# Feed-forward stage: weight sums in place and on VectorE, products in another order, two PSUM banks per read

## What was changed

GpSimd keeps the low parts of the weights of the first four products, the first weight sum, and takes over four differences on the residual; from then on VectorE makes the low parts and sums of the weights. The sums are written over the raw weights, so the four separate buffers for them are gone and the loads of the next unit wait on other steps. The seven products are ordered and signed anew, the operand sums with them, and ScalarE reads the fourth product (index 3) instead of the fifth. PSUM is declared as four tensors of two banks, and one instruction reads both banks of a tile (528 columns for 264). The second half of a product's reads is issued in the loop turn of the next product. Three squares of the hidden layer run on ScalarE as two passes (Relu, Square), where two of them were one VectorE pass. The first and the last product are ordered anew, and the next-to-last product is added to two parts of the result. The diff, cut to its core:

```diff
-ps = [ctx.enter_context(nc.psum_tensor(f"ps{i}", [P, 512], F32)) for i in range(8)]
+ps_two = [ctx.enter_context(nc.psum_tensor(f"ps{i}", [P, 1024], F32)) for i in range(4)]
+ps = [ps_two[i // 2][:, (i % 2) * 512:(i % 2 + 1) * 512] for i in range(8)]
...
-O_SUM = [lain(f"o_sum{k}", at_) for k, at_ in enumerate(o_lo)]
...
+W_FROM = (W11, W12, W2, W22, W2, W22, W12)
...
-ACT_READS = (0, 1, 4)
+PAIRS = SLOTS // 2
+ACT_READS = (0, 1, 3)
+BEGINS, GOES_ON = (0, 2, 4, 5), (1, 3, 6)
...
-    return (0, 2, 4, 6, 1, 3, 5, 7) if n == NG - 1 else tuple(range(SLOTS))
+    return {0: (0, 4, 2, 6, 1, 3, 5, 7), NG - 1: (0, 2, 4, 6, 1, 3, 5, 7)}.get(n, tuple(range(SLOTS)))
...
+def tile_of(ap, k):
...
+    return ap[:, k, :].rearrange("p (s t) -> p s t", s=2)
...
+def banks_of(k):
...
+    return ps_two[k][:, :].rearrange("p (s t) -> p s t", s=2)[:, :, 0:TQ]
...
-            for k, p in ((0, 3), (1, 3), (6, 5), (7, 5), (2, 6), (3, 6), (4, 6), (5, 6)):
-                q.wait_ge(sem("w_lo"), 2 * ((u_ - 1) * PRODUCTS + p) + k % 2 + 1)
+            for k, p in ((0, 0), (1, 0), (6, 5), (7, 5), (4, 4), (5, 4), (2, 6), (3, 6)):
...
-            h, p = 2 * n + q, n % PRODUCTS
...
+            h = 2 * n + q
             pool.wait_ge(sem("w_hi"), h + 1)
-            pool.tensor_tensor(O_LO[h % 4], src[q] if src else O_SUM[h % 4], O_HI[h % 4], ALU.subtract).then_inc(sem("w_lo"), 1)
...
-        def weight_sum(n, q):
...
-                pool.tensor_tensor(W2[q], W2[q], W22[q], ALU.add).then_inc(sem("w_sum"), 1)
...
-                pool.tensor_tensor(W2[q], W2[q], W11[q], ALU.subtract).then_inc(sem("w_sum"), 1)
-                return
...
-            if p == 3:
-                pool.tensor_tensor(O_SUM[h % 4], W2[q], W11[q], ALU.add).then_inc(sem("w_sum"), 1)
...
-        for n in range(NG):
+            pool.tensor_tensor(O_LO[h % 4], W_FROM[n][q], O_HI[h % 4], ALU.subtract).then_inc(sem("w_lo0"), 1)
+
+        for n in range(2):
             for q in range(2):
                 weight_low(n, q)
-                if n % PRODUCTS in (1, 2, 4, 5):
-                    weight_sum(n + 1, q)
+        for q in range(2):
+            for k in (4 + q, 6 + q):
+                pool.wait_ge(sem(f"rw{k}"), 16)
+            pool.tensor_tensor(W2[q], W2[q], W22[q], ALU.add).then_inc(sem("w_sum0"), 1)
+        for n in range(2, POOLED):
+            for q in range(2):
+                weight_low(n, q)
...
+        for i in range(2):
+            for q in range(2):
+                x_, d = pair(x_parts[2 - i], q), pair(x_parts[3], q)
+                pool.tensor_tensor(x_, x_, d, ALU.subtract).then_inc(sem("x_diff"), 1)
...
-            if at_ == 0:
-                if n < 2:
-                    pe.wait_ge(sem("h_lo"), KT + 4 * (n + 1))
-                else:
-                    pe.wait_ge(sem("m_lo"), 2 * (n - 1))
-            if at_ == 0 or order(n)[at_ - 1] // 4 < slot // 4:
-                pe.wait_ge(sem("w_lo"), h + 1)
+            if n == 0 and at_ in (0, 4):
+                pe.wait_ge(sem("h_lo"), 4 if at_ == 0 else KT + 4)
+            if n == 1 and at_ == 0:
+                pe.wait_ge(sem("h_lo"), 2 * KT)
+            if all(before // 4 != slot // 4 for before in order(n)[0:at_]):
+                pe.wait_ge(*low_done(h))
...
-                pe.wait_ge(*read_done(n - 1, slot))
+                pe.wait_ge(*read_done(n - 1, slot // 2))
...
+                if n > 1 and at_ == 0 and k in (0, 2):
+                    pe.wait_ge(sem("m_lo"), 2 * (n - 2) + k // 2 + 1)
...
-                begins, over = k == 0 and p in (0, 2, 3, 5), p in (1, 4, 6)
+                begins, over = k == 0 and (p in BEGINS or n == NG - 1), p in GOES_ON and n < NG - 1
...
-            dst = hid_parts[{0: 3, 1: 0, 4: 2}[p]]
-            act.activation(turn_of(dst, slot), ps[slot][:, 0:TQ], ACT.Relu if p == 1 else ACT.Copy).then_inc(sem("act_read"), 1)
...
+            act.activation(tile_of(dst, k), banks_of(k), ACT.Relu if p == 1 else ACT.Copy).then_inc(sem("act_read"), 1)
...
+        def relu_square(c, done):
+            relus[0] += 1
+            act.activation(c, c, ACT.Relu).then_inc(sem("relu"), 1)
+            act.wait_ge(sem("relu"), relus[0])
+            act.activation(c, c, ACT.Square).then_inc(done, 1)
...
+        def c12_square(n, q):
+            act.wait_ge(sem("dve_read"), read_count(n, 2 * q + 1))
+            relu_square(pair(hid_parts[1], q), sem("c12"))
...
+        for n in range(NG - 1):
+            p, after, ahead = n % PRODUCTS, n and read_by_act(n - 1), n + 2 < NG
...
+            if n:
+                weight_high(n + 1, 0)
...
+            if n == 0:
...
+            weight_high(n + 1, 1)
...
+            if up_unit(n) and p == 6:
+                c21_square(n, 0)
+                c21_square(n, 1)
+            if not up_unit(n) and p == 0:
+                c12_square(n - 1, 1)
+            if ahead:
+                operand_high(n + 2, 0)
+                operand_high(n + 2, 1)
+            if not up_unit(n) and p == 0:
+                c22_square(n - 1, 0)
+                c22_square(n - 1, 1)
+            if read_by_act(n):
+                hidden_read(n, 0)
+                hidden_read(n, 1)
+            if up_unit(n) and p == 6:
+                c12_square(n, 0)

...
-        def to_basis(n, q, part_):
-            u_ = n // PRODUCTS
...
-                    dve.wait_ge(sem("n_h"), 2 * NB * KT)
...
-                    dve.wait_ge(sem("c22"), 2 * (u_ // 2) + q + 1)
...
-                dve.tensor_tensor(b, d, b, ALU.subtract).then_inc(sem("v_basis"), 1)
...
-                dve.tensor_tensor(b, b, a, ALU.add).then_inc(sem("basis_ready"), 1)
...
-        def operand_sum(n, q):
+        def operand_sums(n):
...
+            for at_ in range(sums_of(n)):
+                for q in range(2):
+                    a, b, c, d = (pair(x_, q) for x_ in basis(n))
+                    v = pair(V_SUM[n % 3], q)
...
+                    if p == 2 and own_basis(n):
...
+                            dve.wait_ge(sem("c11"), 2 * (u_ // 2) + q + 1)
+                            dve.wait_ge(sem("c12"), 2 * (u_ // 2) + q + 1)
+                        out, left, right, op = b, a, b, ALU.subtract
+                    elif p == 2:
+                        out, left, right, op = v, b, d, ALU.subtract
...
+                        out, left, right, op = b, b, d, ALU.add
...
+                        out, left, right, op = v, c, b, ALU.subtract
...
+                        out, left, right, op = v, b, a, ALU.subtract
+                    dve.tensor_tensor(out, left, right, op).then_inc(sem("m_sum2"), 1)
...
-        def accumulate(dst, n, slot, op):
...
-            dve.tensor_tensor(x_, x_, ps[slot][:, 0:TQ], op).then_inc(sem("dve_read"), 1)
...
+        def weight_low(n, q):
+            h = 2 * n + q
+            dve.wait_ge(sem("w_hi"), h + 1)
+            dve.tensor_tensor(O_LO[h % 4], W_FROM[n % PRODUCTS][q], O_HI[h % 4], ALU.subtract).then_inc(sem("w_lo"), 1)
...
+        def weight_sum(u_, p, q):
+            if p == 2:
+                for k in (4 + q, 6 + q):
+                    dve.wait_ge(sem(f"rw{k}"), 16 * (u_ + 1))
+                out, left, right, op = W2[q], W2[q], W22[q], ALU.add
...
+                out, left, right, op = W2[q], W2[q], W11[q], ALU.subtract
...
+                out, left, right, op = W22[q], W2[q], W22[q], ALU.subtract
...
+                out, left, right, op = W12[q], W12[q], W2[q], ALU.subtract
+            dve.tensor_tensor(out, left, right, op).then_inc(sem("w_sum"), 1)
...
+        def read(n, k):
...
+            dve.wait_ge(sem("slot_done"), pair_done(n, k))
...
             if up_unit(n):
+                x_ = tile_of(hid_parts[3], k)
...
                 if p < 6:
-                    accumulate(hid_parts[3], n, slot, ALU.add if p == 2 else ALU.subtract)
+                    dve.tensor_tensor(x_, x_, banks_of(k), ALU.add if p == 4 else ALU.subtract).then_inc(sem("dve_read"), 1)
...
+            if n == NG - 2:
+                dve.wait_ge(sem("f_x"), 2 * (k // 2) + 2)
+                x_ = tile_of(x_parts[3], k)
+                dve.tensor_tensor(x_, x_, banks_of(k), ALU.subtract).then_inc(sem("x22_read"), 1)
+                x_ = tile_of(x_parts[2], k)
+                dve.tensor_tensor(x_, x_, banks_of(k), ALU.subtract).then_inc(sem("dve_read"), 1)
+                return
+            x_ = tile_of(x_parts[(3, 0, 3, 2, 3, 3, 1)[p]], k)
+            dve.tensor_tensor(x_, x_, banks_of(k), ALU.subtract if p in (2, 5) else ALU.add).then_inc(sem("dve_read"), 1)
...
+        for n in range(NG - 2):
+            u_, p = divmod(n, PRODUCTS)
+            if n and not read_by_act(n - 1):
+                read(n - 1, 2)
+                read(n - 1, 3)
+            if up_unit(n) and p == 6:
+                c21_sum(n, 0)
+                c21_sum(n, 1)
+            if n + 1 >= POOLED:
+                weight_low(n + 1, 0)
+                weight_low(n + 1, 1)
+            operand_sums(n + 2)
+            if not read_by_act(n):
```

(186 more changed lines are left out.)

101 lines of the change are left out of this document (30 added, 71 removed).

## What the kernel has to compute

```python
def rmsnorm(x, g):
    xf = x.astype(jnp.float32)
    y = xf * lax.rsqrt(jnp.mean(xf * xf, axis=-1, keepdims=True) + EPS)
    return (y * g.astype(jnp.float32)).astype(x.dtype)
...
    hf = rmsnorm(x, p['norm_ff']) @ p['w_ff1']
    x = x + jnp.square(jax.nn.relu(hf)) @ p['w_ff2']
...
    y_prompt = rmsnorm(xp, norm_final)
...
    y_sample = rmsnorm(xs, norm_final)
```

## Baseline

| what | us |
|---|---|
| median of three runs (lowest, highest) | 1741.57 (1738.95, 1743.17) |
| the profiled execution's own time | 1741.16 |
| its span in the profile | 1739.4 |
| feed-forward stage in the trace, first to last matmul of the products | 1006.5 to about 1722 |
| VectorE busy in 1006.4 to 1722.0 | 647.1 |
| GpSimd busy in 1006.4 to 1722.0 | 599.3 |
| ScalarE busy in 1006.4 to 1722.0 | 289.7 |

### Profiler output for the unedited kernel

How to read it: one execution, slowest core, us unless ns; L and a number is a source line. 1 busy time by engine, 2 the same in 40 slices (tenths; PEclk the granted TensorE clock), 3 DMA queues, 4 the chain that set the end, 5 groups by cost and what they waited for, 6 DMA issues and landing times. The chain is left out here.

```text
span 1739.4 us, 37076 instructions
## 1 busy us (share of the span) xinstructions
PE 1630.8 (94%) x15862; PEld 1478.0 (85%) x15862; DVE 1224.1 (70%) x1765; ACT 653.7 (38%) x1193; POOL 792.3 (46%) x367
## 2 busy tenths in 40 slices
PE   8999989999899998999999979989999998999895
PEld 5666679999888996599986568989999998999894
DVE  7655576731465655745533699996899689968998
ACT  4443645311333332212243343334533443354332
POOL 1010213332212210433000159699969996999691
PEclk9999999999899998999999999999999999999998
DMA  4110011111323204501060101111111111111102
GB/s 152 55 38 25 25 41 38 43 49 35 66 46 67 45 15 174 212 13 49 25 258 9 49 1 49 50 37 62 49 49 38 61 52 46 38 62 61 38 1 100
DMA packets 53299, 100.92 MB, mean 58 GB/s; under 512 B 7856, under 2 KB 34848, under 8 KB 52880
## 3 DMA queue, kind: packets, MB, share of 16 engines
q1 hardware_dynamic: 52032, 96.25, 17.5%
q0 software_dynamic: 1104, 2.32, 0.5%
HBM read 90.38 MB, written 7.58 MB: 56 GB/s over the span
## 5 line engine op out<-in xcount | busy, mean ns | idle before, releaser
L2147 PE MATMUL ps<-v_hi,o_hi 128*128 128x264 f32 x1792 | 517.5, 289 | 39.1 <-issue 20.6
L2148 PE MATMUL ps<-v_lo,o_hi 128*128 128x264 f32 x1792 | 513.4, 287 | 0.0
L2149 PE MATMUL ps<-v_hi,o_lo 128*128 128x264 f32 x1792 | 512.9, 286 | 0.0
L2147 PEld LDWEIGHTS ps<-v_hi,o_hi 128*128 128x128 f32 x1792 | 341.7, 191 | 44.0 <-issue 22.7
L2148 PEld LDWEIGHTS ps<-v_lo,o_hi 128*128 128x128 f32 x1792 | 342.0, 191 | 0.2
L2149 PEld LDWEIGHTS ps<-v_hi,o_lo 128*128 128x128 f32 x1792 | 341.9, 191 | 0.0
L1893 POOL TENSOR_TENSOR o_lo<-regW,o_hi 128x1024 fp32r<-128x1024 f32 x24 | 66.1, 2767 | 228.1 <-ACT o_hi L2320 228.1
L451 PE MATMUL ps<-regH,regW 128*128 128x352 f32 x528 | 164.0, 465 | 4.0 <-DVE regH L857 3.8
L1893 POOL TENSOR_TENSOR o_lo<-o_sum,o_hi 128x1024 fp32r<-128x1024 f32 x48 | 153.5, 3212 | 0.0
L451 PEld LDWEIGHTS ps<-regH,regW 128*128 128x128 f32 x528 | 99.2, 191 | 60.2 <-issue 6.5
L409 POOL TENSOR_TENSOR more_ra<-regW,cst 128x1024 fp32r<-128x1024 f32 x16 | 31.8, 1990 | 224.6 <-PE ps L445 138.2
(11 more groups left out here) (500 smaller groups left out, 3582.7 us busy)
## 6 DMA issues: line engine op xcount, KB each, us to landing
raw<-w_ff_in SPq DMA_DIRECT2D x32, 512.0 KB, 4.3
regW<-w_in_in SPq DMA_DIRECT2D x27, 512.0 KB, 3.4
regW<-w_ff_in SPq DMA_DIRECT2D x24, 512.0 KB, 3.4
regA<-xT_in SPq DMA_DIRECT2D x6, 1408.0 KB, 15.3
regA<-scr SPq DMA_DIRECT2D x48, 96.0 KB, 3.6
feat<-cv_in SPq DMA_DIRECT2D x8, 512.0 KB, 15.0
regH<-ck_in SPq DMA_DIRECT2D x8, 512.0 KB, 8.3
ext<-w_ff_in SPq DMA_DIRECT2D x8, 512.0 KB, 3.4
```

The costliest lines, as they stand in the source:

```text
L2147: pe.matmul(bank, hi, x_hi, start=begins, stop=False, skip_group_check=over)
L2148: pe.matmul(bank, hi, x_lo, start=False, stop=False, skip_group_check=over)
L2149: ins = pe.matmul(bank, lo, x_hi, start=False, stop=(k == 3), skip_group_check=over)
```

## Forecast, written ahead of the run

The prediction took TensorE to bound the stage nearly everywhere, with only its gaps to win: 31 us at the turns, 9 at the start and 5 at the end, 45 us in all, 1741.6 to 1696 us, range 1686 to 1712.

## Measured

Change in run time: -2.8%.

The kernel went from 1742.37 us (median of four runs, 1738.95 to 1744.22) to 1694.02 us (1686.11 to 1696.69): ratio 0.9717, 95% interval 0.968 to 0.9755. The profiled execution of the changed kernel took 1686.11 us, span 1684.3 us.

What follows compares the result with a forecast made beforehand.

Steps and rivals of the forecast that it cites:

- The number of matmuls and their pace stay, only gaps can be won: Whole stage: TensorE bounds it nearly everywhere, 101 matmuls start in 12 us at full pace; the change can win only gaps.
- About 31 us from the stops at the four turns: Four down units, before the third product: TensorE stops and then runs at a lower clock; all 31 us expected back.
- The stop is a chain on VectorE, squared block, two passes for the operand sum, high part, low part: Before a down unit's third product: this chain causes the stop, each VectorE pass over 3 us beside GpSimd.
- Silencing GpSimd speeds up VectorE: Down units: VectorE passes slowed beside GpSimd drop to 1.2 us each, so VectorE's 22 more passes per unit stay hidden.
- the predicted 72 us: VectorE's estimated work in a down unit, with reads of about 0.6 us, against 82 us of matmuls: close, but hidden.
- 9 us at the start of the stage: Up to 1078 us about 16 us are lost; 9 expected back, since GpSimd still disturbs VectorE there.
- 5 us at the end: End of the stage: the 5.7 us wait should shrink, winning 5 us.
- The sum, 45 us: Whole kernel: 31 at the turns, 9 at the start and 5 at the end, taking 1741.6 to 1696 us.
- The way to the slower side, VectorE's passes staying near 2.4 us: Down units: with GpSimd silent, VectorE would still need some 125 us each, ending the kernel near 2000 us; slower 0.03.

## Looking back

### Why the prediction was right, and where its reason was not

The main cause of the gain: at each of the four turns from an up unit to its down unit, TensorE stopped for GpSimd's low parts of the weights. In the trace of the kernel before, GpSimd made seven passes there without a gap, 23 us in all, and TensorE restarted 0.09 us after the last. The passes were that long because VectorE and GpSimd, working at the same time, slowed each other: GpSimd's took about 3.4 us where they take 2.4 us alone, VectorE's 3.1 us where they take 1.25 us alone. Of the 46.6 us that the stage lost, 32.5 us lie from the start of the eighth product (the first of the second unit) to the start of the last, 593.3 to 560.8 us, and there the gaps are gone: every product takes 11.64 to 11.71 us. Either half of the change does most of this alone. With the old order kept and only the weight work moved to VectorE that stretch took 566.5 us; with the new order and the weight work left on GpSimd it took 563.5 us, although there the two engines still slowed each other. The two gains do not add up, since both remove the same stops.

**The number of matmuls and their pace stay, only gaps can be won: right.** 560.8 us for 48 products is 11.68 us each, what undisturbed products took before.

**About 31 us from the stops at the four turns: right in size.** It was 32.5 us.

**The stop is a chain on VectorE, squared block, two passes for the operand sum, high part, low part: this step failed.** It took the wait booked as "issue" for VectorE's. In the trace of the kernel before, the operand's low part was finished at 1300.87 us, and TensorE restarted at 1306.58 us, 0.09 us after GpSimd's last low part of the weights. That last low part was the seventh pass in an unbroken row of about 3.4 us each, which the prediction had not looked at. Nor is that chain the whole of it. With two of the seven passes cut to one column, the stretch fell only to 577.7 us, because GpSimd then waited for ScalarE, and ScalarE for VectorE. With ScalarE's order changed so that both high parts of weights came first, GpSimd ran early, but the stretch took 601.7 us: the waits went over to VectorE's late reads of PSUM (25.0 us in 20 pieces). In the old order, moving the one engine's work ahead made the other late. The size of the gain came out right all the same, because the change takes the weight work off GpSimd and so removes this chain too; the prediction had counted on GpSimd's silence only to speed up VectorE. That much was luck.

**Silencing GpSimd speeds up VectorE: right, and it is why the place counts.** The same old operand sums came every 3.38 us beside a busy GpSimd and, with the squares on ScalarE moved, every 1.51 us while it idled. So one pass on GpSimd costs VectorE about 1.9 us, while the same pass takes VectorE 1.22 us. VectorE does the weight work in less time than it lost by having it done next to it: with only that work moved, 24 passes more, it was busy 77.0 us in a down unit instead of 83.9 us. In the changed kernel it was 69.5 us, near the predicted 72 us, with reads of two banks at 0.70 us where 0.6 us had been assumed. The Trainium skill, "SBUF — State Buffer", section "SBUF: two separate sides", says that a VectorE instruction with two inputs in SBUF and a GpSimd instruction that reads SBUF exclude each other for a whole instruction. The traces agree: the period of 3.38 us is only a little less than the 1.25 us and 2.4 us that the two passes take alone, one after the other, and the reads of PSUM between them kept their 0.42 us.

**9 us at the start of the stage: too much.** It was 6.7 us: 4.0 us ahead of the first product and 2.7 us in the first seven, and the latter is within the scatter between traces (99.2 and 102.7 us with the old code there). The first product starts earlier, but the second then waits 6.2 us for ScalarE's read of the first one's banks. In ScalarE's order this read stands behind the operand's high parts, which waited 12.0 us for VectorE's sum behind the norm. The granted clock was 0.63 on average over the 12 us around the end of this wait, in which 52 matmuls started instead of 101.

**5 us at the end: too little.** It was 7.4 us, most of which either half of the change brings alone: from the start of the last product to the end the kernel before took 40.4 us, the one with only the weight work moved 35.4 us, the one with only the new order 35.9 us. Part of it is again VectorE beside GpSimd. Eight additions took 12.5 us in all before the change; pairs beside GpSimd's last passes took 4.9 us, pairs after these (GpSimd ends at 1701.43 us) 1.3 us. After the change four additions of twice the width, made ahead of the next-to-last product, took 4.8 us, but four more reads of PSUM (0.70 us each) have come in, since that product is now added to two parts. The lines of VectorE, before (two lines of its timeline, then the sum) and after (mean ns of one behind the busy time):

```profile
1697.06 4.93 DVE L2703 TENSOR_TENSOR regA<-regA 128x528 f32<-128x528 f32 x2
1702.71 1.33 DVE L2703 TENSOR_TENSOR regA<-regA 128x528 f32<-128x528 f32 x2
...
L2703 DVE TENSOR_TENSOR regA<-regA 128x528 f32<-128x528 f32 x8 | 12.5, 1604 | 0.1
```

```profile
L2805 DVE TENSOR_TENSOR regA<-regA 128x1056 f32<-128x1056 f32 x4 | 4.8, 1253 | 0.0
```

**The sum, 45 us.** The stage lost 46.6 us, and the medians differ by 48.4 us (1741.6 less 45 is 1696.6, not 1696). That the sum is so close is in part luck, since the start brought 2.3 us less than predicted and the end 2.4 us more.

**The way to the slower side, VectorE's passes staying near 2.4 us: did not come.** With GpSimd silent they took 1.22 us (1024 columns) and 1.25 us (1056 columns).

What stays open: which piece of the new order matters most (one operand sum instead of two at the turn, the squares on ScalarE, two banks per read). These were not tried one by one. No run takes away the slowing alone and leaves the work where it was: that the work of the old order fits without it is shown only with VectorE doing all of it.

### What to carry to other kernels

Before work is given to GpSimd, price what it takes from VectorE: here a pass on GpSimd took 2.4 us alone, cost VectorE 1.9 us, and would have taken VectorE 1.22 us. When a wait is booked as "issue", look for the instruction on any engine that ends right before the restart, and do not name the chain that was already in mind. And where two engines hold each other up, moving one chain earlier may only hand the wait to the other, as it did here. What helped was two passes less in GpSimd's chain (15.6 us), the work of both on VectorE alone (26.8 us), or the new order (29.8 us).

### What the runs showed that was not expected

- Five passes instead of seven in the chain of GpSimd gave 15.6 of the 32.5 us (577.7 us).
- Moving work earlier made the kernel slower: with both high parts of weights first on ScalarE the ratio was 1.0057 (1.0031 to 1.0083), although GpSimd's waits almost vanished.
- The old order with the weight work on VectorE runs the first seven products in 91.1 us, faster than the changed kernel's 96.5 us. The read by ScalarE that TensorE waits for there is a place where the new order loses. Counted from the last matmul block ahead of the stage, the two are nearer (109.0 and 110.4 us), since the new order starts its first product 4 us earlier.
